# Moving the query norm, the gate product and the block compression in a fused attention step

## The chip, the cores and the metric

The kernel runs on one core of one Trainium2 chip. The metric is the device time of one execution in microseconds. Three runs of the kernel before gave 1822.34, 1824.98 and 1827.28 us; the median is 1824.98.

## What is computed

The reference is a two-layer step of a decoder model for one prompt of 256 tokens and for 8 sequences of 8 new tokens each (320 rows in all, width 2048). Layer 1 is a short convolution with gates. Then one shared product gives keys and values of three branches (compressed, selected, window). Layer 2 is the query layer: it makes queries and three gated branch outputs out of the normalised rows, attends and projects. The part that matters here:

```python
def shared_kv(h, pos, g_kv, w_kv, g_k):
    kv = (rms_norm(h, g_kv) @ w_kv).reshape(B, T, N_BRANCH, 2, N_KV, HEAD_DIM)
    k = rope(rms_norm(kv[:, :, :, 0], g_k[:, None, :]), pos)
    ...
def compress(rows, w_cmp):           # blocks of 64 rows, one weight per row and head
    kvc = jnp.einsum('bnlcgd,lcg->bncgd', blocks, w_cmp)
    ...
def nsa_query(x, pos, g, w_qz, g_q):
    u = rms_norm(x, g) @ w_qz
    q = rope(rms_norm(u[..., :HD].reshape(B, T, N_KV, GRP, HEAD_DIM), g_q), pos)
    z = jax.nn.silu(u[..., HD:4 * HD]).reshape(B, T, N_BRANCH, N_HEADS, HEAD_DIM)
    gate = jax.nn.sigmoid(u[..., 4 * HD:]).reshape(B, T, N_BRANCH, N_HEADS, 1)
    return q, z * gate
```

All inputs and outputs are float32.

## The kernel before

Every wide product is made transposed: 128 output features by 320 rows, in 16 steps over the width (`KT`). Each float32 factor is split into a high part of reduced precision and the rest, and three products (`products`) give the full one. The normalised rows lie in `hn_hi` and `hn_lo`, the weights pass through a ring: SP loads a quarter unit into one of four slots of `wring`, ScalarE casts a granule of two row tiles to `w_hi` (`lead_w`), POOL subtracts to `w_lo` (`rests`, `rest_of`), and TensorE multiplies. `w_hi` and `w_lo` hold four granules. A unit is 256 output features; it is two half units of four granules, and a granule is 12 products (2 output tiles, 2 row tiles, 3 products). `half_unit` waits per granule for `split_out` and, in the first unit of a stage, for the pieces of the normalised rows (`hn_out`). `w_used` counts the granules that TensorE has left.

The stages follow each other: mixing units, output of layer 1, 12 units for keys and values (three loop steps of four units: two of keys, two of values), 8 query units (`U_QUERY` to `U_OUT`), then the main loop of eight steps with the z units and the attention, and the output product.

The five engines run programs of their own, in order, and meet at semaphores; the order of each is written out by hand. What stands around the change:

- TensorE, end of the KV stage: after the last value half unit (n=7 of i=2) the transposes of value half 0 (`turn_v(i * 2, raw, 0)`), then of half 1 (`turn_v(5, sq, 1)`), the gate products (48 output rows, 16 x 3 products, bank 4), the compression products (`w2`, banks 6 and 7), a wait for the exponential `ge_out`, and then the query loop. After each query unit come the sums for the head norm (`head_sums`), one unit late and inside the next; the last ones and the transposes of `pcvT` follow the loop. The main loop begins with a pair of key transposes, `cmp_scores` (which waits for POOL's `stage_sample`) and `z_part(0)`.
- VectorE: `head_norm` of the keys, `v_rows` (copies transposed values out of the banks), `scale_rows(NORM_B, ...)`, which makes eight pieces of two row tiles (two scalings each into a ring of four buffers `hnf_b`, and the subtraction `rest` to `hn_lo` after ScalarE's cast), `v_rows(2, 1)`, the copies `pcK` and `pcvT`, adding one to the gate exponential, then the head norms of the eight query units, at the end the copy `pcV`.
- ScalarE: casts of the weights, `squares` and `root` of the head norms, the casts `lead(NORM_B, ...)` to `hn_hi`, the cast of the gate weights `wg_hi`, the exponential of the gates, the copies to `vts`, and twelve stores of key and value rows in one block; after that the store of the gates.
- POOL: `rests(0, U_QUERY)`, the gate weights' low part `wg_lo`, `rests(U_QUERY, U_OUT)`; the first four z weight splits (`zsplit`), then `stage_sample(0)` after the last rotation (`rope_out`), then the main loop's splits.
- SP: the weight loads, then the first key pages (`key_pages`) and z tiles (`zload`); it waits for `gates_out` before the main loop.

`wg_hi` and `wg_lo` lie in the memory of the first two granules of `w_hi` and `w_lo`; the gate weights `wgt` lie behind the ring's four slots, where the second key page comes later.

## Time and profile before

| | |
|---|---|
| median of three runs | 1824.98 us |
| span of the profiled execution | 1823.9 us |
| TensorE, matmul busy | 1739.7 us, 95% of the span |
| TensorE, weight load busy | 1625.1 us, 89% |
| POOL busy | 1149.1 us, 63% |
| VectorE busy | 867.0 us, 48% |
| ScalarE busy | 689.5 us, 38% |
| DMA | 385.92 MB, 212 GB/s on average |
| chain that ended last | TensorE 75%, POOL 11%, issue 11%, VectorE 2% |

The profile is one execution. Its page gives the span from the first to the last instruction, 1.1 us under the median. Busy times overlap. A row of the timeline has the start in us, the duration in us (for several merged instructions of all of them), the engine, the line of the kernel, the operation, the written and read tensors, and in brackets the idle time before it with what ended it. PE is TensorE, PEld its weight load, DVE is VectorE, ACT is ScalarE, an engine's name with a q is its queue, which issues DMAs. Matmuls overlap their neighbours, so a matmul's distance to the next start is what one costs.

### The profile page before, as it was taken

Reading aid. Unit: us, or ns where it says so; the run is one execution under the profiler, and the core shown is the slowest. Engines: PE = TensorE matmul, PEld = TensorE weight load, DVE = VectorE, ACT = ScalarE, POOL = GpSimd, SP = SyncE. Lnnn points to the kernel's source line nnn. Section 1 sums busy time; section 2 is a strip of 40 time slices with the busy share of each in tenths; the row PEclk is TensorE's granted clock in tenths of the full one; section 3 lists DMA queues with packets and bytes.
Section 4 is the critical chain, followed back from the end, with each engine's and each line's share of the span. In section 5 each row is a group of like instructions: output and inputs, shape, how many; then the busy total and the mean of one; then the engine's idle time right before and its main releaser. Section 6 shows DMA issues by size and latency. Waiting matters only on the chain.

```text
span 1823.9 us, 41903 instructions
## 1 busy us (share of the span) xinstructions
PE 1739.7 (95%) x14517; PEld 1625.1 (89%) x14517; DVE 867.0 (48%) x1124; ACT 689.5 (38%) x1298; POOL 1149.1 (63%) x990
## 2 busy tenths in 40 slices
PE   5999999999999998999899889999999999999798
PEld 2999999999999997999799879888898888888798
DVE  4324214313323116453648955766657566666500
ACT  3333333333334444444444333333333343434333
POOL 1566666666667774777466756665666656665575
PEclk9999999999999999999899989999999999999899
DMA  8587888878874445565465666877677676775453
GB/s 252 161 260 261 264 258 253 260 256 268 268 251 155 150 158 189 191 221 168 137 198 172 194 186 209 249 222 241 215 233 223 202 255 215 251 219 189 142 169 101
DMA packets 274614, 385.92 MB, mean 212 GB/s; under 512 B 18727, under 2 KB 210620, under 8 KB 273980
## 3 DMA queue, kind: packets, MB, share of 16 engines
q1 hardware_dynamic: 269370, 375.53, 64.9%
q10 hardware_dynamic: 5156, 9.39, 1.5%
q8 instruction: 35, 0.57, 0.1%
q14 instruction: 53, 0.43, 0.1%
HBM read 375.46 MB, written 25.90 MB: 220 GB/s over the span
## 4 chain that ended last, share of the span: by engine, by line
PE 75%; issue 11%; POOL 11%; DVE 2%; DMA 0%; ACT 0%; POOLq 0%; SPq 0%; DVEq 0%; ACTq 0%
PE ps L675 67%; POOL w_lo L610 11%; PE ps L679 7%; DVE big L1169 1%; DVE big L1162 0%; DMA big<-in_x_sample 0%; DVE hn_lo L1149 0%; DVE big L1264 0%; POOLq L609 0%; DVE big L1176 0%; DVE big L1265 0%; POOLq L621 0%; ACT big L1664 0%; ACT big L1665 0%; POOL w_hi L616 0%
## 5 line engine op out<-in xcount | busy, mean ns | idle before, releaser
L610 POOL TENSOR_TENSOR w_lo<-wring,w_hi 128x512 fp32r<-128x512 f32 x672 | 912.6, 1364 | 431.2 <-ACT w_hi L1575 366.3
L675 PE MATMUL ps<-hn_hi,w_hi 128*128 128x320 f32 x2960 | 948.1, 320 | 34.9 <-DVE hn_lo L1149 16.7
L675 PE MATMUL ps<-hn_lo,w_hi 128*128 128x320 f32 x2960 | 921.4, 311 | 0.0
L675 PE MATMUL ps<-hn_hi,w_lo 128*128 128x320 f32 x2960 | 921.1, 311 | 0.0
L675 PEld LDWEIGHTS ps<-hn_hi,w_hi 128*128 128x128 f32 x2960 | 561.0, 190 | 63.4 <-issue 50.7
L675 PEld LDWEIGHTS ps<-hn_lo,w_hi 128*128 128x128 f32 x2960 | 561.9, 190 | 1.7 <-issue 0.2
L675 PEld LDWEIGHTS ps<-hn_hi,w_lo 128*128 128x128 f32 x2960 | 561.1, 190 | 0.7
L1575 ACT CAST w_hi<-wring 128x512 fp32r<-128x512 f32 x480 | 295.6, 620 | 542.5 <-PE ps L675 530.8
L616 POOL TENSOR_SCALAR w_hi<-wring 128x512 fp32r<-128x512 f32 x128 | 84.4, 659 | 138.8 <-PE ps L675 82.6
L675 PE MATMUL ps<-big 128*32 128x512 f32 (+7 forms) x1216 | 137.0, 372 | 16.7 <-POOL big L638 10.7
L318 ACT COPY big<-ps 128x512 f32<-128x512 f32 x160 | 86.9, 590 | 160.4 <-PE ps L679 159.1
L675 PEld LDWEIGHTS ps<-big 128*32 128x32 f32 (+3 forms) x1216 | 78.7, 134 | 44.9 <-issue 30.1
L1199 DVE TENSOR_TENSOR big<-big,ps 128x512 f32<-128x512 f32 x8 | 5.5, 688 | 234.0 <-PE ps L675 234.0
L679 PE MATMUL ps<-ident,big 128*128 128x128 f32 (+4 forms) x569 | 101.1, 290 | 13.2 <-DMA big<-in_x_sample 9.2
L1328 DVE RECIPROCAL big<-big 128x640 f32<-128x640 f32 x24 | 99.7, 4153 | 0.8
L679 PEld LDWEIGHTS ps<-ident,big 128*128 128x128 f32 (+4 forms) x569 | 67.7, 141 | 33.6 <-issue 14.1
L610 POOL TENSOR_TENSOR w_lo<-big,w_hi 128x512 fp32r<-128x512 f32 x64 | 91.7, 1432 | 5.3
L679 PE MATMUL ps<-ident,wring 128*128 128x128 f32 x608 | 88.9, 275 | 0.9 <-DVE big L1262 0.9
L616 POOL TENSOR_SCALAR w_hi<-big 128x512 fp32r<-128x512 f32 x64 | 41.6, 651 | 72.3 <-DMA big<-in_w_qz 37.6
L679 PEld LDWEIGHTS ps<-ident,wring 128*128 128x128 f32 x608 | 70.8, 142 | 16.5 <-issue 16.2
L675 PE MATMUL ps<-big,w 128*32 128x128 f32 x2048 | 64.1, 279 | 2.2 <-DVE w L1190 2.2
L1264 DVE RECIPROCAL big<-big 128x640 f32<-128x640 f32 x14 | 58.1, 4153 | 15.6 <-ACT big L1670 15.6
(158 smaller groups left out, 1277.3 us busy)
## 6 DMA issues: line engine op xcount, KB each, us to landing
wring<-in_w_in_a SPq DMA_DIRECT2D x128, 512.0 KB, 5.5
big<-in_cache_kv SPq DMA_DIRECT2D x128, 512.0 KB, 5.5
wring<-in_cache_kv SPq DMA_DIRECT2D x192, 256.0 KB, 3.9
wring<-in_w_qz SPq DMA_DIRECT2D x128, 256.0 KB, 3.9
wring<-in_w_kv SPq DMA_DIRECT2D x48, 512.0 KB, 3.5
wring<-in_w_out_a SPq DMA_DIRECT2D x32, 512.0 KB, 3.2
wring<-in_w_qz SPq DMA_DIRECT2D x32, 512.0 KB, 3.9
wring<-in_state_win SPq DMA_DIRECT2D x64, 256.0 KB, 3.9
```

Of the source, the lines that this page charges most:

```text
L318: ins = copy(KTb[:, g, :], ps[:, bank, :])
L610: nc.gpsimd.tensor_tensor(w_lo[:, h], raw, as_f32(w_hi[:, h]), ALU.subtract).then_inc(split_out, 1)
L616: nc.gpsimd.tensor_scalar(w_hi[:, h], raw, 1.0, 0.0, ALU.mult, ALU.add).then_inc(hi_out, 1)
L675: return nc.tensor.matmul(out, lhsT, rhs, start=start, stop=stop, **kw)
L679: return nc.tensor.transpose(out, in_, ident[0:n, 0:n])
L1169: v.tensor_reduce(ssum[:, bass.ds(q, 1), :].rearrange("p o t -> p (o t)"), xsq[:, bass.ds(q * 4, 4), :].rearrange("p k t -> p t k"), AX.X, ...
L1199: v.tensor_tensor(cpad[:, :, 2:], csb[:, :, 0:NP], ps[:, 2:4, 0:NP], ALU.mult)
L1264: link(v.reciprocal(rs, rs))
L1328: link(v.reciprocal(ezm, ezm))
L1575: s.copy(w_hi[:, g % HS], slot[g // GPS % WS][:, g % GPS * GK:(g % GPS + 1) * GK, :]).then_inc(hi_out, 1)
```

## The change

What the diff does:

- ScalarE's casts to `hn_hi` for the query norm (`lead_b`) are issued inside the last value unit, piece 0 to 3 each followed by a cast of a query weight granule, and pieces 4 to 7 after it in the same way. Each waits until TensorE has left the old piece.
- VectorE runs `scale_rows` right after the last key head norm, with three buffers instead of four; `v_rows(2, 0)` is called inside it, before piece 4.
- TensorE goes from the transposes of value half 0 into the query units. The transposes of value half 1 come after the first query unit, followed by a wait for VectorE's copies. The loop over the two halves of the query stage is unrolled.
- The gate products (now in bank 2), the compression products, and what follows from them stand after the last head sums. `wg_hi` and `wg_lo` are made shortly before.
- ScalarE's copies to `vts` come in the first query unit, its twelve stores in pairs between the casts of units 0 to 2. It also takes over the copies `pcK`, `pcvT` and `pcV` from VectorE, after the exponential of the gates.
- VectorE adds one to the gates after the last head norm; SP instead of ScalarE stores the gates, between the first loads of the main loop, and waits for them to land.
- POOL makes z splits 0 and 1 after the gate products, 2 and 3 after `stage_sample(0)`.

```diff
-        hnf_b = [big[:, a:a + 2 * NT].rearrange("p (k t) -> p k t", t=NT) for a in (HEADS, *range(HEADS + 4 * NT, HEADS + 10 * NT, 2 * NT))]
+        hnf_b = [big[:, a:a + 2 * NT].rearrange("p (k t) -> p k t", t=NT) for a in range(HEADS + 4 * NT, HEADS + 10 * NT, 2 * NT)]
...
             zload(0, 5)
+            sp.wait_ge(gd_out, 1)
+            sp.dma_start(gates_dram, gd[0:GATES]).then_inc(gates_out, 16)
             sp.wait_ge(gates_out, 16)
...
-            rests(0, U_QUERY)
+            rests(0, U_OUT)
             pool.wait_ge(wg_out, 1)
             nc.gpsimd.tensor_tensor(wg_lo, wgt, as_f32(wg_hi), ALU.subtract).then_inc(wg_out, 1)
-            rests(U_QUERY, U_OUT)
...
             def step(i, more):
+                pool.wait_ge(pv_out, 1)
...
-            for n in range(HS):
-                zsplit(0, n)
+            pool.wait_ge(g_full, 1)
+            zsplit(0, 0)
+            zsplit(0, 1)
...
             pool.wait_ge(vts_out, 2)
-            pool.wait_ge(pv_out, 1)
-            pool.wait_ge(gd_out, 1)
-            pool.wait_ge(gates_out, 16)
+            pool.wait_ge(kv_store, 16 * 12)
             pool.wait_ge(x1_store, 16)
             stage_sample(0)
+            zsplit(0, 2)
+            zsplit(0, 3)
...
                         turn_v(i * 2, raw, 0)
-            turn_v(5, sq, 1)
-
-            pe.wait_ge(hv_out, 6)
+            for i in range(2):
+                for n in range(8):
+                    u, half = n // 2, n % 2
+                    if half == 0:
+                        pe.wait_ge(sqr_out, i * 4 + 6 + u + 1)
+                    if i == 0 and n == 2:
+                        pe.wait_ge(vt_out, 3 + 18)
+                    half_unit(i * 32 + (U_QUERY + n) * HALF, 2 * (u % 2), half, NORM_B if u == 0 else 0,
+                              (lambda: head_sums(i * 4 + 6 + u - 1)) if half == 0 and u >= 1 else None)
+                    if i == 0 and n == 1:
+                        turn_v(5, sq, 1)
+                head_sums(i * 4 + 6 + 3)
...
             pe.wait_ge(wg_out, 2)
             for kt in range(KT):
-                if kt % GK == 0:
...
+                last = products(ps[0:GATES, 2, 0:NT], (wg_hi[:, kt, :], wg_lo[:, kt, :]),
+                                (hn_hi[:, kt, :], hn_lo[:, kt, :]), kt == 0, kt == KT - 1)
             last.then_inc(g_full, 1)
 
             pe.wait_ge(w2_done, 2)
             pe.wait_ge(kt_out, 3 + 9)
-            pe.wait_ge(vt_out, 3 + 18)
...
             last.then_inc(pc_full, 1)
-            pe.wait_ge(ge_out, 1)
-
-
-            with pe.Fori(0, 2) as i:
...
-                head_sums(i * 4 + 6 + 3)
             pe.wait_ge(pc_out, 2)
             for g in range(G):
                 last = tr(ps[0:PBK, 6, g * HD:(g + 1) * HD], pcvT[:, g, :])
...
+                    if part == 8:
+                        pe.wait_ge(ge_out, 1)
...
-            def scale_rows(n, gcol, buf):
+            def scale_rows(n, gcol, buf, beside=lambda q: None):
 
                 for q in range(PIECES + 2):
+                    beside(q)
...
                     head_norm(i * 2 + gp, vecT[:, bass.ds(i + 96, 1)], [(kro[:, 2 * gp:2 * gp + 2, :], lambda a: a)], before)
-                v_rows(i, 0)
-            dve.wait_ge(rope_out, 7)
-            scale_rows(NORM_B, 2 * KT, hnf_b)
+                if i == 2:
+                    dve.wait_ge(rope_out, 7)
+                    scale_rows(NORM_B, 2 * KT, hnf_b, lambda q: v_rows(2, 0) if q == 4 else None)
+                else:
+                    v_rows(i, 0)
             v_rows(2, 1)
-            dve.wait_ge(pc_full, 1)
...
-            v.tensor_scalar(gd[0:GATES], gd[0:GATES], 1.0, None, ALU.add).then_inc(gd_out, 1)
...
             link.leave(2)
-            dve.wait_ge(pv_full, 1)
-            v.tensor_copy(pcV.rearrange("p g d -> p (g d)")[0:PBK], ps[0:PBK, 6, :]).then_inc(pv_out, 1)
-            dve.wait_ge(gates_out, 16)
+            dve.wait_ge(ge_out, 1)
+            v.tensor_scalar(gd[0:GATES], gd[0:GATES], 1.0, None, ALU.add).then_inc(gd_out, 1)
...
                 lead_w(i, at, 28, 32)
+                def lead_b(q):
+                    act.wait_ge(*raws(NORM_B)(q))
+                    act.wait_ge(w_used, HS + U_QUERY * HALF - PIECES + q + 1)
+                    lead_piece(q, normed(hnf_b))
                 for tt, (t0, nt) in enumerate(TOK):
                     act.wait_ge(kt_full, i * 3 + tt + 1 + 1)
                     s.copy(kto[0:nt, bass.ds(i, 1), tt, :].rearrange("p o c -> p (o c)"), ps[0:nt, KT_BANKS[tt], :]).then_inc(kt_out, 1)
+                if i == 2:
+                    for q in range(4):
+                        lead_b(q)
+                        lead_w(i, at, 32 + q, 33 + q)
                 act.wait_ge(w_used, (i * 8 + (1 + U_KV + 8)) * HALF)
                 act.wait_ge(hs_full, i * 2 + 2)
                 s.copy(sq, ps[:, 2:4, 0:NT]).then_inc(vr_out, 1)
...
-            act.wait_ge(wg_in, 16)
-            act.wait_ge(w_used, HS + U_QUERY * HALF)
-            s.copy(wg_hi, wgt).then_inc(wg_out, 1)
-            lead(NORM_B, normed(hnf_b), raws(NORM_B))
-            act.wait_ge(g_full, 1)
-            lead_w(0, U_QUERY * HALF, 0, HS)
-            s.activation(gd[0:GATES], ps[0:GATES, 4, 0:NT], ACT.Exp, scale=-1.0).then_inc(ge_out, 1)
-            act.wait_ge(kt_out, 3 + 9)
-            act.wait_ge(vt_out, 3 + 18)
-            s.copy(vts[:, :, 0:2, :], vto[:, 1:3, 0:2, :]).then_inc(vts_out, 1)
-            s.copy(vts[0:NS, :, 2, :], vto[0:NS, 1:3, 2, :]).then_inc(vts_out, 1)
-            for br in range(3):
-                for c, src in ((0, kto), (1, vto)):
...
+            for q in range(4, PIECES):
+                lead_b(q)
+                lead_w(0, U_QUERY * HALF, q, q + 1)
+
+            def store_rows(br, c, src):
+
+                if br < 2:
+                    act.dma_start(rows_p[0, :, 2 * br + c].rearrange("(t p) g d -> p t (g d)", p=P), src[:, br, 0:2, :]).then_inc(kv_store, 16)
+                    act.dma_start(rows_s[:, :, 2 * br + c].rearrange("b t g d -> (b t) (g d)"), src[0:NS, br, 2, :]).then_inc(kv_store, 16)
+                else:
+                    act.dma_start(win_p[0, :, c].rearrange("(t p) g d -> p t (g d)", p=P), src[:, br, 0:2, :]).then_inc(kv_store, 16)
+                    act.dma_start(win_s[:, WIN - T:WIN, c].rearrange("b t g d -> b t (g d)"), src[0:NS, br, 2, :]).then_inc(kv_store, 16)
...
             for i in range(2):
                 at, last = U_QUERY * HALF, i == 1
-                lead_w(i, at, HS, 12)
                 if i == 0:
-                    act.wait_ge(gd_out, 1)
-                    act.dma_start(gates_dram, gd[0:GATES]).then_inc(gates_out, 16)
+                    lead_w(0, at, PIECES, 12)
+                else:
+                    lead_w(1, at, HS, 12)
                 for u in range(4):
+                    if last and u == 3:
+                        act.wait_ge(wg_in, 16)
+                        act.wait_ge(w_used, HS + U_OUT * HALF - 2)
+                        s.copy(wg_hi, wgt).then_inc(wg_out, 1)
                     squares(i * 4 + 6 + u, i * 8 + (1 + U_QUERY + 2 * u + 2), 2 * (u % 2), 18)
                     lead_w(i, at, 8 * u + 12, min(8 * u + 15, 32 if last else 32 + HS))
+                    if i == 0 and u == 0:
+                        act.wait_ge(kt_out, 3 + 9)
+                        act.wait_ge(vt_out, 3 + 18)
+                        s.copy(vts[:, :, 0:2, :], vto[:, 1:3, 0:2, :]).then_inc(vts_out, 1)
+                        s.copy(vts[0:NS, :, 2, :], vto[0:NS, 1:3, 2, :]).then_inc(vts_out, 1)
                     root(i * 4 + 6 + u)
-                    lead_w(i, at, 8 * u + 15, min(8 * u + 20, 32 if last else 32 + HS))
+                    if i == 0 and u < 3:
+                        for c, src in ((0, kto), (1, vto)):
+                            lead_w(i, at, 8 * u + 15 + 2 * c, 8 * u + 17 + 2 * c)
+                            store_rows(u, c, src)
+                        lead_w(i, at, 8 * u + 19, 8 * u + 20)
+                    else:
+                        lead_w(i, at, 8 * u + 15, min(8 * u + 20, 32 if last else 32 + HS))
+            act.wait_ge(g_full, 1)
+            s.activation(gd[0:GATES], ps[0:GATES, 2, 0:NT], ACT.Exp, scale=-1.0).then_inc(ge_out, 1)
+            act.wait_ge(pc_full, 1)
+            s.copy(pcK.rearrange("p g n -> p (g n)"), ps[:, 6, 0:G * PBK]).then_inc(pc_out, 1)
+            s.copy(pcvT[:].rearrange("p g n -> p (g n)"), ps[:, 7, 0:G * PBK]).then_inc(pc_out, 1)
+            act.wait_ge(pv_full, 1)
+            s.copy(pcV.rearrange("p g d -> p (g d)")[0:PBK], ps[0:PBK, 6, :]).then_inc(pv_out, 1)
...
-            act.wait_ge(gates_out, 16)
...
                     s.copy(zgP[:, u], z[:, :, 0:NP])
+                    if u == 0:
+                        act.wait_ge(gates_out, 16)
                     s.copy(zS[:, u, bass.ds(i * 2, 2), :], z[:, :, NP:NT]).then_inc(ze_out, 1)
```

## Rows read from the trace of the kernel before

**Rows 1.** The page: TensorE's busy time, and the costliest groups of POOL and ScalarE.

```profile
PE 1739.7 (95%) x14517; PEld 1625.1 (89%) x14517; DVE 867.0 (48%) x1124; ACT 689.5 (38%) x1298; POOL 1149.1 (63%) x990
...
L610 POOL TENSOR_TENSOR w_lo<-wring,w_hi 128x512 fp32r<-128x512 f32 x672 | 912.6, 1364 | 431.2 <-ACT w_hi L1575 366.3
...
L1575 ACT CAST w_hi<-wring 128x512 fp32r<-128x512 f32 x480 | 295.6, 620 | 542.5 <-PE ps L675 530.8
```

**Rows 2.** Stretch, length, busy us of PE, PEld, DVE, ACT, POOL, clock, DMA, GB/s.

```profile
910.40:918.00 7.60, 7.57 (x35) 7.60 (x36) 1.47 (x3) 2.30 (x2) 1.30 (x2) 0.65 1.02 315
```

**Rows 3.** Timeline of TensorE from the last value half unit to unit 1.

```profile
881.15 0.39 PE L675 MATMUL ps<-hn_hi,w_hi 128*128 128x320 f32 x1
...
888.28 0.82 PE L679 MATMUL ps<-ident,big 128*128 128x128 f32 x6
...
894.18 0.47 PE L675 MATMUL ps<-hn_hi,w_hi 128*48 128x320 f32 x1 [3.35 <-DVE hn_lo L1149]
...
906.02 4.36 PE L675 MATMUL ps<-w,big 128*128 128x2 f32 x32
...
910.43 0.61 PE L675 MATMUL ps<-hn_hi,w_hi 128*128 128x320 f32 x1
...
921.59 0.42 PE L675 MATMUL ps<-hn_hi,w_hi 128*128 128x320 f32 x1 [1.48 <-POOL w_lo L610]
...
932.25 1.24 PE L675 MATMUL ps<-big,ones 128*128 128x320 f32 x4
```

**Rows 4.** Timeline of VectorE: end of the last key head norm, first value copies.

```profile
878.00 1.81 DVE L1275 TENSOR_TENSOR big<-big 128x640 f32<-128x640 f32 x1
...
888.76 1.08 DVE L1283 COPY big<-ps 128x256 f32<-128x256 f32 x3 [8.96 <-PE ps L679]
```

**Rows 5.** Timeline of VectorE and POOL in the norm ahead of the KV stage.

```profile
693.54 0.82 DVE L1149 TENSOR_TENSOR hn_lo<-big,hn_hi 128x640 fp32r<-128x640 f32 x1
...
695.20 0.82 DVE L1149 TENSOR_TENSOR hn_lo<-big,hn_hi 128x640 fp32r<-128x640 f32 x1
...
697.89 0.81 DVE L1149 TENSOR_TENSOR hn_lo<-big,hn_hi 128x640 fp32r<-128x640 f32 x1
...
700.59 0.81 DVE L1149 TENSOR_TENSOR hn_lo<-big,hn_hi 128x640 fp32r<-128x640 f32 x1
...
700.67 3.37 POOL L610 TENSOR_TENSOR w_lo<-wring,w_hi 128x512 fp32r<-128x512 f32 x2 [0.35 <-ACT w_hi L1575]
...
704.32 0.81 DVE L1149 TENSOR_TENSOR hn_lo<-big,hn_hi 128x640 fp32r<-128x640 f32 x1
```

**Rows 6.** Larger stores' issue on ScalarE's queue (min/median/max ns), and a `vts` copy.

```profile
L1714 ACTq DMA_DIRECT2D out<-big x4: 414/1150/1784, 906.3 to 911.0; - x4
...
909.87 1.89 ACT L1707 COPY big<-big 128x2048 f32<-128x2048 f32 x1
```

**Rows 7.** Timeline of TensorE from the last head sums into the main loop.

```profile
1040.08 1.34 PE L675 MATMUL ps<-big,ones 128*128 128x320 f32 x4 [1.39 <-ACT big L1665]
...
1041.27 0.60 PE L679 MATMUL ps<-ident,pcvT 128*4 128x128 f32 x4
...
1042.80 1.09 PE L679 MATMUL ps<-ident,wring 128*128 128x128 f32 x8 [0.93 <-DVE big L1262]
...
1054.62 1.40 PE L675 MATMUL ps<-big 128*128 128x128 f32 x18 [10.74 <-POOL big L638]
...
1061.93 1.07 PE L675 MATMUL ps<-big 128*32 128x512 f32 x8
```

**Rows 8.** Timeline of VectorE: the last rotation, and the copy behind it.

```profile
1049.07 0.82 DVE L1268 TENSOR_TENSOR big<-big,cosT 128x640 f32<-128x640 f32 x1
...
1052.90 0.68 DVE L1316 COPY big<-ps 4x512 f32<-4x512 f32 x1 [0.21 <-DVE big L1275]
```

**Rows 9.** Gate store (KB, us to landing); SP's waits (total, times, longest).

```profile
gates<-big ACTq DMA_DIRECT2D x1, 60.0 KB, 3.5
...
SPq L455 <- PE ps L679: 12.3, 2, 11.0
```

More of the change, by code:

```diff
@@ L833, in _ @@
                         turn_v(i * 2, raw, 0)
-            turn_v(5, sq, 1)
-            pe.wait_ge(hv_out, 6)
+            for i in range(2):
[10 more added lines that the diff above has]
+                head_sums(i * 4 + 6 + 3)
             pe.wait_ge(wg_out, 2)
             for kt in range(KT):
-                if kt % GK == 0:
-                    pe.wait_ge(hn_out, PIECES * (NORM_B - 1) + kt // GK + 1)
-                last = products(ps[0:GATES, 4, 0:NT], (wg_hi[:, kt, :], wg_lo[:, kt, :]), (hn_hi[:, kt, :], hn_lo[:, kt, :]),
-                                kt == 0, kt == KT - 1)
+                last = products(ps[0:GATES, 2, 0:NT], (wg_hi[:, kt, :], wg_lo[:, kt, :]),
+                                (hn_hi[:, kt, :], hn_lo[:, kt, :]), kt == 0, kt == KT - 1)
             last.then_inc(g_full, 1)
@@ L852, in _ @@
             last.then_inc(pc_full, 1)
-            pe.wait_ge(ge_out, 1)
-            with pe.Fori(0, 2) as i:
-                for n in range(8):
-                    u, half = n // 2, n % 2
-                    if half == 0:
-                        pe.wait_ge(sqr_out, i * 4 + 6 + u + 1)
-                    half_unit(i * 32 + (U_QUERY + n) * HALF, 2 * (u % 2), half, NORM_B if u == 0 else 0,
-                              (lambda: head_sums(i * 4 + 6 + u - 1)) if half == 0 and u >= 1 else None)
-                head_sums(i * 4 + 6 + 3)
             pe.wait_ge(pc_out, 2)
```

12 lines of the change are left out of this document (removed).

## The prediction

> **What bounds the kernel now.** The page's engine line comes first: TensorE is busy 95% of the span [rows 1]. So only stretches where TensorE waits, or runs at its lower clock, can give time back. The second view is TensorE's timeline around the one place where it stands still for a reason that the change touches, the end of the KV stage [rows 3]. One half unit of 48 products there runs from 881.15 to 888.28 us, which is 7.13 us or 0.1485 us a product: the full-speed price used below. At 888.28 the transposes of a value half start. Next come a wait of 3.35 us for VectorE's `hn_lo`, the 48 gate products from 894.18 on, which follow the normalised pieces one by one, 32 compression products of 4.36 us, and only at 910.43 the first query product. The first query unit is slow as well: in 910.4 to 918.0 the granted clock was 0.65, between the two levels of 1.2 and 2.4 GHz [rows 2], and by 921.59 TensorE had waited 1.48 us for a split weight tile [rows 3]. The head sums inside unit 1 start at 932.25, after two granules (24 products, 3.56 us) of unit 1. So unit 1 began at 932.25 - 3.56 = 928.69. From the end of the KV products to there 928.69 - 888.28 = 40.4 us go by, for one unit of 96 products that takes 14.26 us at full speed.
>
> The third place is the end of the query stage [rows 7]. The last query product ends at 1040.08 - 1.39 = 1038.69, which I call T0. TensorE then has only head sums, four transposes and a pair of key transposes, and waits 10.74 us, until 1054.62, for POOL's copies, which wait for VectorE's last head norm. This is room for the moved products.
>
> **First seam, after the change.** Gone from between KV and query are 48 gate products, 32 compression products, the wait for `hn_lo` and the wait for the exponential. What stays is the transposes of value half 0 (0.82 us) and unit 0 (2 x 7.13 = 14.26). The transposes of value half 1 move behind unit 0 (0.82 again). After them stands the new wait, `vt_out` at 21: VectorE must empty the three banks before unit 1 starts, and everything on TensorE is queued behind it. In the trace such transposes began at 888.28, the three copies at 888.76, and these took 1.08 [rows 4]: they end 1.56 us after the first transpose, 0.74 after the 0.82. So without further stalls unit 1 begins 0.82 + 14.26 + 0.82 + 0.74 = 16.6 us after 888.28. That is 40.4 - 16.6 = 23.8 us earlier.
>
> **The new supply of normalised rows.** VectorE's head norm ends at 878.00 + 1.81 = 879.8 [rows 4], and raw pieces can be written from there. But low part 2 stands behind `v_rows(2, 0)`, whose transposes TensorE issues only after its last value product. VectorE is back at 888.76 + 1.08 = 889.84, and low part 2 is written 0.81 later, at 890.7 (0.81 from [rows 5]). TensorE starts unit 0 at 889.1 and wants a piece every 12 products, 1.78 us: piece 2 at 892.7, piece 7 at 889.1 + 7 x 1.78 = 901.6. Pieces 3 to 7 each cost VectorE two scalings and one subtraction while POOL splits weights. The nearest rows are those of the KV norm, where the same operations run beside the same splits [rows 5]: low parts start at 693.54, 695.20, 697.89, 700.59 and 704.32, so a piece took 1.66, 2.69, 2.70 and 3.73 us, the longest over two splits that follow each other. At 2.70, piece 7 is there at 890.7 + 5 x 2.70 = 904.2, and TensorE stands 2.6 us; the last piece has no scaling beside it, so about 1 us less. I take a stall of 1.5. Its bounds are 0 (1.66 is under TensorE's 1.78) and 890.7 + 5 x 3.73 - 901.6 = 7.7.
>
> Here the Trainium skill speaks against the change: SBUF — State Buffer, section "Who interferes with whom", has VectorE and GpSimd share one port pair under an exclusive lock. What that would do here in full force is rival 2. The trace agrees in kind, by the growth from 1.66 to 3.73 [rows 5].
>
> ScalarE's part has more room: high pieces 0 to 3 and the first four query weight tiles are written during the last value unit, each needing only granules that TensorE has left. Pieces 4 to 7 alternate with weight tiles, each after VectorE's scaling, so the stall above covers them.
>
> **Stores and the `vts` copies on ScalarE.** In the trace twelve stores are issued in one block; one of the larger kind takes 0.41 to 1.78 us, median 1.15 [rows 6], and TensorE's 1.48 us wait came behind that block. Now six pairs lie between casts. A cast may run once TensorE leaves the tile four granules back, and its split is wanted three granules later: 3 x 1.78 = 5.3, less 0.62 for the cast and 1.36 for the split [rows 1], leaves 3.3 us. A pair at the median, 2.3 us, fits; two of the longest, 3.56, miss by 0.3. The `vts` copies, 1.89 us for the large one [rows 6] and some 1.0 for the half as wide one, now stand ahead of a square root and the first pair; if all falls together, 2.9 + 2.3 misses 3.3 by 1.9. Bounds 0 and 1.9 + 5 x 0.3 = 3.4; I take 0.5, nearer to the median row.
>
> **Second seam.** Added after T0 on TensorE are 7.13 us of gate products and 4.36 of compression. From the rows [rows 7]: T0 + 1.39 wait for the squares + 1.34 head sums + 7.13 + 4.36 + about 0.93 for ScalarE to empty two banks (as long as the wait for an engine at 1042.80) + 0.60 transposes + 1.09 key pair = T0 + 16.84, or 1055.5 on the old clock. The old first sample product came at 1054.62. The other path is VectorE's: its rotation ended at 1052.90 - 0.21 = 1052.7 [rows 8]. It no longer copies `pcV` before POOL starts (0.68 and a handover, about 0.9 saved). But POOL now does two splits right after the gate products, beside the rotation's five operations of 0.82 each [rows 8]; one such operation took 1.81 in the KV stage [rows 4]. So this path moves by -0.9 to 5 x 0.99 - 0.9 = +4.1; its middle is 1.6 late, 1056.2. TensorE's own is 0.9 late. I take their middle, 1.2. Against it, TensorE no longer idles 10.74 us first: from 1054.62 to the first scores at 1061.93 took 7.31 us; a sample product block of 1.40, two z parts of 1.78 and a key pair of 1.09 make 6.05 at full speed, so 1.26 comes back. Net 0. Bounds -2.2 and +5, the latter if VectorE's path takes its 4.1 and nothing comes back.
>
> The other moved parts are hidden. `wg_hi`'s cast and `wg_lo` lie beside the last two granules (3.56 us before T0). Z splits 0 and 1 lie in what was the 10.74 us wait, splits 2 and 3 behind POOL's copies; TensorE wants split 2 only after two z parts, a key pair and the scores. The wait for `wg_out` holds SP's second key load, and all behind it, some 4 us, while TensorE does the moved products; without that cover the 4 us would be on the path.
>
> **Sum.** 23.8 - 1.5 - 0.5 + 0 = 21.8 us. The profiled span, 1823.9, would become 1802.1; the median of the runs shown is 1824.98, 1.1 above that span, so the median becomes 1803.2. In the main loop only three waits are new (`pv_out` on POOL, `ge_out` before z part 8, `gates_out` in the first exponential), each on work that is done long before it is asked for; TensorE bounds that loop, so the shift is kept to the end.
>
> **Rivals.** (1) VectorE starves TensorE: each piece costs 3.73 [rows 5], the stall is 7.7 instead of 1.5, and the time 1809.4. For it: POOL splits through most of unit 0. Against it: two other pieces took 2.7. Chance 12%.
>
> (2) The same in full force: each of a piece's three operations waits out a whole split of 1.36 [rows 1], 1.66 + 4.08 = 5.74 a piece, the stall 890.7 + 5 x 5.74 - 901.6 = 17.8, the time 1819.5. Against it: no piece in [rows 5] took over 3.73. Chance 2%. This is the lock of the skill's page, met by every operation.
>
> (3) The tail takes gain back: TensorE is granted half speed over gate and compression products, 7.13 + 4.36 again = 11.5, so the second seam costs about 10 us: 1813. For it: the 1.39 us wait just ahead. Against it: TensorE works unbroken before that. Chance 7%.
>
> (4) The change does less than it says: nothing is ready before `v_rows(2, 0)`, and all eight pieces come after 889.84. At 1.66 the first is there at 891.5, 2.4 us after 889.1; at 2.70 the last at 911.4, 9.8 late: 1804 to 1811.5. Against it: VectorE is free from 879.8. Chance 6%.
>
> (5) Slower: SP's queue. SP itself now waits for `gd_out`, writes the gates and waits until they have landed, with z tile 6, key page 5 and every later load behind it. In the trace SP waited 11.0 us there for TensorE to free page 5's slot, and the gates took 3.5 us to land [rows 9]. After the change `gd_out` and z tile 5 come at about 1057.5, the landing at 1061, and the slot is free at 1055.8 + 1.40 + 1.78 + 1.09 = 1060.1: one us late, before a load that is wanted several us later. It ends slower once the landing comes some 28 us later than that, 22 for the gain and 6 for this room; with a landing of 35 us more, 1832. Nothing in the trace lands so late. Chance 3%.
>
> **How the numbers follow.** The forecast, 1803.2, has 70%, with a range of its own of 1798.5 to 1807. The low end is no stall and half of the tail's best, 1803.2 - 1.5 - 0.5 - 1.1 = 1800.1, and some of the 2.6 us by which the shown runs fall below their median. For 8 in 10 the range goes to 1810.5, which takes in rival 1 and most of (4). A measurement can tell about 0.3%, 5.5 us, from no change. Rival (5) is slower, and (2) lies on the bound: faster 0.95, within 0.02, slower 0.03.
>
> **What would show it.** Right: the first query product 1 us after the last value product; waits on `hn_lo` in unit 0 of 1 to 2 us in all; gate products right after the last head sums, at full clock; the first sample product at its old distance from T0 or 1 to 2 us more. Wrong: waits on `hn_lo` of over 5 us (1, 2), the lower clock after T0 (3), all scalings behind `v_rows` (4), SP idle past the time when page 5's slot is free (5).

## The result and the profile after

The changed kernel took 1809.92 us (median of 4 runs, 1808.88 to 1813.74), the kernel before beside it 1825.45 (1822.34 to 1827.28): a ratio of 0.992 with a 95% interval of 0.9907 to 0.9933. Run again later, it took 1806.35 (1805.08 to 1808.09) against 1824.82: 0.9901, 0.9885 to 0.9918. So it is faster by 15.5 to 18.5 us, where 21.8 were forecast; both medians lie over the forecast's 1803.2 and in the wide range to 1810.5; the first lies over the 1807 at which the forecast's own range ends. The profiled span fell from 1823.9 to 1808.2.

Three rows of the changed kernel's page answer to [rows 1]. TensorE's busy time hardly moved; what went is mostly idle time.

```profile
span 1808.2 us, 41856 instructions
PE 1736.8 (96%) x14517; PEld 1623.1 (90%) x14517; DVE 874.0 (48%) x1121; ACT 678.3 (38%) x1292; POOL 1159.1 (64%) x990
L612 POOL TENSOR_TENSOR w_lo<-wring,w_hi 128x512 fp32r<-128x512 f32 x672 | 918.0, 1372 | 418.4 <-ACT w_hi L1573 352.1
```

**First seam.** TensorE's timeline of the changed kernel from the transposes of value half 0 to the first product of unit 1: the first query product, and those rows that wait (it answers to [rows 3]):

```profile
889.19 0.82 PE L682 MATMUL ps<-ident,big 128*128 128x128 f32 x6
889.76 0.39 PE L678 MATMUL ps<-hn_hi,w_hi 128*128 128x320 f32 x1
...
897.48 0.41 PE L678 MATMUL ps<-hn_hi,w_hi 128*128 128x320 f32 x1 [0.43 <-POOL w_lo L612]
...
900.15 0.39 PE L678 MATMUL ps<-hn_hi,w_hi 128*128 128x320 f32 x1 [0.66 <-DVE hn_lo L1150]
...
902.92 0.39 PE L678 MATMUL ps<-hn_hi,w_hi 128*128 128x320 f32 x1 [0.77 <-DVE hn_lo L1150]
...
906.60 0.82 PE L682 MATMUL ps<-ident,big 128*128 128x128 f32 x6
908.19 0.38 PE L678 MATMUL ps<-hn_hi,w_hi 128*128 128x320 f32 x1 [0.78 <-issue]
```

Unit 1 starts 19.0 us after the transposes, where it took 40.4: 21.4 us gained, 2.4 short of the 23.8 without stalls. The first three waits make 1.86 of the 2.4; a part of the rest is the start after each of them (897.48 to 897.73 is 0.25 us, not 0.15). The wait for the banks, 0.78, is the forecast's 0.74. The granted clock in 891.8 to 908.0 was 1.00, so the slow first unit of [rows 2] is gone too.

**Between the seams** the kernel lost time. From unit 1 to T0 (the end of the last query product, 1021.51 - 1.39 = 1020.12) it took 111.9 us, 110.0 before. The row is in TensorE's timeline of the changed kernel, at the head sums of query unit 3; the same wait was 1.91 us before, at 976.25:

```profile
957.61 2.42 PE L678 MATMUL ps<-big,ones 128*128 128x320 f32 x4 [3.71 <-ACT big L1663]
```

**Second seam.** TensorE's timeline of the changed kernel behind T0 (it answers to [rows 7]):

```profile
1021.51 1.34 PE L678 MATMUL ps<-big,ones 128*128 128x320 f32 x4 [1.39 <-ACT big L1663]
1022.45 0.55 PE L678 MATMUL ps<-hn_hi,w_hi 128*48 128x320 f32 x1
...
1029.71 3.98 PE L678 MATMUL ps<-w,big 128*128 128x2 f32 x32
1034.02 1.01 PE L682 MATMUL ps<-ident,pcvT 128*4 128x128 f32 x4 [0.34 <-ACT pcvT L1747]
1034.83 1.91 PE L682 MATMUL ps<-ident,wring 128*128 128x128 f32 x8
1037.19 1.40 PE L678 MATMUL ps<-big 128*128 128x128 f32 x18 [0.45 <-POOL big L639]
1038.52 0.64 PE L678 MATMUL ps<-hn_hi,w_hi 128*128 128x320 f32 x1
...
1045.19 1.07 PE L678 MATMUL ps<-big 128*32 128x512 f32 x8
```

The first sample product comes at T0 + 17.07, the forecast's 17.1. But the first scores come at T0 + 25.07; they came at T0 + 23.24. The key pair takes 1.91 instead of 1.09, and z part 0, which starts at 1038.52, 3.36 instead of 1.78. The windows view of the changed kernel has the reason in its third column from the end, the granted clock: 0.50, the lower level (1.2 GHz).

```profile
1032.80:1043.00 10.20, 9.41 (x53) 8.24 (x53) 4.55 (x10) 1.92 (x6) 9.67 (x15) 0.50 0.47 135
```

**The account.** From the transposes of value half 0 to the first scores took 1061.93 - 888.28 = 173.65 us before and 156.00 after: 17.65 gained (21.4 - 1.9 - 1.8). In the second profile of the changed kernel it took 155.82. So for this kernel the stretch repeats within 0.2 us, and it is the measure used below. What follows it, to the end of the span, took 762.0 us before, 763.0 after, and 760.3 in the second profile: whole times of one kernel differ by more than the effects sought here.

### The profile page after: what moved, and what is told of

Its sections match the earlier page's. It is cut to its first block, busy times and chain, and to the rows that moved or that the text cites. A ratio compares the mean times of both kernels' runs of the same rounds, so it can differ in the third digit from the quotient of the medians.

```text
span 1808.2 us, 41856 instructions
## 1 busy us (share of the span) xinstructions
PE 1736.8 (96%) x14517; PEld 1623.1 (90%) x14517; DVE 874.0 (48%) x1121; ACT 678.3 (38%) x1292; POOL 1159.1 (64%) x990
## 4 chain that ended last, share of the span: by engine, by line
PE 72%; POOL 13%; issue 11%; DVE 2%; DMA 1%; ACT 0%; POOLq 0%; SPq 0%; ACTq 0%; DVEq 0%
PE ps L678 65%; POOL w_lo L612 12%; PE ps L682 7%; DMA wring<-in_w_qz 1%; DVE big L1171 1%; DMA big<-in_x_sample 0%; DVE big L1164 0%; DVE hn_lo L1150 0%; DVE big L1326 0%; POOLq L611 0%; POOL w_hi L618 0%; DVE big L1178 0%; DVE big L1384 0%; POOLq L623 0%; DVE big L1389 0%
## 5 line engine op out<-in xcount | busy, mean ns | idle before, releaser
L678 PE MATMUL ps<-hn_hi,w_hi 128*128 128x320 f32 (+1 forms) x2960 | 946.0, 320 | 32.0 <-DVE hn_lo L1150 13.2
L678 PE MATMUL ps<-hn_hi,w_lo 128*128 128x320 f32 (+1 forms) x2960 | 919.0, 310 | 0.0
L678 PE MATMUL ps<-hn_lo,w_hi 128*128 128x320 f32 (+1 forms) x2960 | 918.9, 310 | 0.0
L678 PEld LDWEIGHTS ps<-hn_hi,w_hi 128*128 128x128 f32 (+1 forms) x2960 | 559.3, 189 | 59.6 <-issue 50.5
L678 PEld LDWEIGHTS ps<-hn_lo,w_hi 128*128 128x128 f32 (+1 forms) x2960 | 559.9, 189 | 1.9 <-issue 0.2
L678 PEld LDWEIGHTS ps<-hn_hi,w_lo 128*128 128x128 f32 (+1 forms) x2960 | 559.1, 189 | 0.4
L618 POOL TENSOR_SCALAR w_hi<-wring 128x512 fp32r<-128x512 f32 x128 | 90.0, 703 | 138.0 <-PE ps L678 80.5
```

The source lines that it names most:

```text
L618: nc.gpsimd.tensor_scalar(w_hi[:, h], raw, 1.0, 0.0, ALU.mult, ALU.add).then_inc(hi_out, 1)
L678: return nc.tensor.matmul(out, lhsT, rhs, start=start, stop=stop, **kw)
```

## The experiments

The theory ahead of the runs: three terms were mis-sized. The pieces come late by VectorE and POOL; the stores, now spread over units 0 to 2, meet SP's traffic and make weights late; and the two-column compression products bring the clock down. Each had a rival.

**Where `v_rows` stands.** The diff is that of `vrows_first`; `vrows_last` has `q == 8`, behind the last piece.

```diff
-                    scale_rows(NORM_B, 2 * KT, hnf_b, lambda q: v_rows(2, 0) if q == 4 else None)
+                    scale_rows(NORM_B, 2 * KT, hnf_b, lambda q: v_rows(2, 0) if q == 0 else None)
```

> The changed kernel with VectorE's copies of value half 0 ahead of the first normalised piece instead of ahead of piece 4, so that no piece of the query norm is written during the last value unit; the gate and compression products stay at the end. Theory (the early start is needed, as in the fourth rival of the prediction): the first piece comes 2 to 3 us after TensorE could start, and pieces at 1.7 to 2.9 us each then hold it back: 4 to 10 us of waits on hn_lo instead of 1.4, unit 1 starts 22 to 28 us after the last value product instead of 19.0, and the time is 1813 to 1819. Rival (the gain is that of the moved products alone, and the order of the norm matters little): waits under 3 us, unit 1 after 19 to 21 us, the time 1810 to 1812.

> The changed kernel with VectorE's copies of value half 0 behind piece 7's scaling instead of ahead of piece 4. Theory: the 1.9 us that TensorE still stands in query unit 0 (0.43 for a weight tile, 1.43 for hn_lo) come from the place of these copies, which hold low part 2 and all behind it until the last value product is done. Then the waits on hn_lo are under 0.3 us and unit 1 starts 17 to 17.5 us after the last value product instead of 19.0; the time is 1 to 2 us under 1809.9. Rival: VectorE and POOL blocking each other sets the pace of the pieces wherever the copies stand (three of the eight scaling pairs took 3.1 us instead of 1.0); then waits of 1 to 2 us stay.

`vrows_first`: 1816.63 us, ratio 0.995 (0.9934 to 0.9966). From the transposes to unit 1 took 26.9 us instead of 19.0. So writing pieces early is worth 7.9 us; the other 13.5 of the 21.4 come with the moved products. The size was as expected, the form not: waits for `hn_lo` stayed at 1.8 us in all, and a wait of 4.59 for `w_lo` came, since ScalarE casts the weight tiles behind the pieces; a second of 0.71 followed, and from 893.3 to 900.1 TensorE ran at the low clock. `vrows_last`: 1808.78 us, 0.99 (0.9873 to 0.9928), and the first seam's waits unchanged (0.42, 0.67, 0.77, 0.78). There its rival held: the place of `v_rows` behind piece 4 costs nothing.

**POOL's splits made small**, for query units 0 and 1; most of the low weights of these units are then not written. The diff shows the subtraction in `rest_of` and the one that the run has in its place.

```diff
-nc.gpsimd.tensor_tensor(w_lo[:, h], raw, as_f32(w_hi[:, h]), ALU.subtract)
+nc.gpsimd.tensor_tensor(w_lo[:, g % HS, :, 0:8], raw[:, :, 0:8], as_f32(w_hi[:, g % HS, :, 0:8]), ALU.subtract)
```

> POOL's subtractions for the weight tiles of query units 0 and 1 cover 16 columns of a tile row pair instead of 512; ScalarE's casts, VectorE's pieces and TensorE's products stay (the rest of the low weights is left stale). In the changed kernel a pair of scalings beside a split took 3.08 to 3.10, without one 1.00, and the first seam ran 19.0 us from the last value product to unit 1, 2.4 over the 16.6 without stalls: waits of 0.43 for w_lo, 0.66 and 0.77 for hn_lo, and 0.78 for the banks. Theory: POOL's splits hold VectorE up. Then the pairs take 1.0 throughout, no wait for hn_lo or w_lo is over 0.3, and the seam takes 16.6 to 17.3. Rival: the pieces go by ScalarE's alternation of piece and weight casts, or by v_rows between them: waits for hn_lo stay at 1.2 or more in all, the seam stays over 18.3.

VectorE's timeline, the pairs of scalings of two pieces in the changed kernel, and then four in a row in `small_splits`:

```profile
894.54 1.00 DVE L1164 SCALAR_TENSOR_TENSOR big<-big,vecT 128x320 f32<-128x320 f32 x2
895.46 0.81 DVE L1150 TENSOR_TENSOR hn_lo<-big,hn_hi 128x640 fp32r<-128x640 f32 x1
896.20 3.08 DVE L1164 SCALAR_TENSOR_TENSOR big<-big,vecT 128x320 f32<-128x320 f32 x2
```

```profile
892.55 1.00 DVE L1169 SCALAR_TENSOR_TENSOR big<-big,vecT 128x320 f32<-128x320 f32 x2
...
894.21 1.00 DVE L1169 SCALAR_TENSOR_TENSOR big<-big,vecT 128x320 f32<-128x320 f32 x2
...
895.87 1.00 DVE L1169 SCALAR_TENSOR_TENSOR big<-big,vecT 128x320 f32<-128x320 f32 x2
...
897.54 1.00 DVE L1169 SCALAR_TENSOR_TENSOR big<-big,vecT 128x320 f32<-128x320 f32 x2
```

With the splits small every pair takes 1.00, a piece comes every 1.66 us, and no wait for `hn_lo` is left. In the changed kernel POOL's splits of 895.24 to 898.93 lay over the pair of 3.08. So the theory holds for the pieces. The seam itself took 17.8 us (one run), between the two expectations, because of one wait of 1.16 for POOL at 899.41. POOL's timeline of `small_splits` shows what it waited for:

```profile
894.91 4.44 POOL L631 TENSOR_TENSOR w_lo<-wring,w_hi 128x16 fp32r<-128x16 f32 x1 [3.40 <-ACT w_hi L1578]
```

Half of these small splits take 0.22 us or less. This one took 4.44, and VectorE was busy without a gap all through it; it ended as VectorE's first gap came (899.27 to 899.33). So the hold seems to go both ways: in this run VectorE's chain held up POOL. The rule of the Trainium skill that the prediction named (SBUF — State Buffer, "Who interferes with whom") agrees in kind with both. VectorE is held, but some pairs between splits are not, so a piece costs 1.66 to 3.7 and not 5.74.

**What made the head sums of unit 3 late.** ScalarE's timeline of the changed kernel ahead of that wait:

```profile
951.39 0.62 ACT L1573 CAST w_hi<-wring 128x512 fp32r<-128x512 f32 x1 [1.24 <-DMA wring<-in_w_qz]
...
954.65 0.62 ACT L1573 CAST w_hi<-wring 128x512 fp32r<-128x512 f32 x1 [1.49 <-DMA wring<-in_w_qz]
...
956.27 0.69 ACT L1662 COPY big<-ps 128x640 f32<-128x640 f32 x1
```

The copy and the squares stand behind casts that wait 1.24 and 1.49 us for weights. In 936 to 954 SP copies a 2016 KB window from memory to memory, and ScalarE's stores are on the way. The DMA view of this stretch, its issues (KB each, median us to landing):

```profile
wring<-in_w_qz SPq DMA_DIRECT2D x5, 512.0 KB, 9.7
out<-in_state_win SPq DMA_DIRECT2D x1, 2016.0 KB, 13.1
out<-big ACTq DMA_DIRECT2D x2, 512.0 KB
```

Before, around the copy of the same window (954 to 972), the weights landed in 4.7 us and the copy in 10.0; no store was there. `no_window_copy` leaves out one of eight copies, that of this stretch, and makes the next one behind the query loop (first part of the diff); `stores_late` moves the stores to units 4 to 6 (second part).

```diff
-                window_copy(i + 6)
...
-                    if i == 0 and u < 3:
+                    if last and u < 3:
```

> The changed kernel without the copy of one sequence's window rows that SP issues between the two halves of the query weights; that copy is left out (the rows of sequence 6 are not written), the next one is issued behind the loop as before. In the changed kernel TensorE stood 3.71 us before the head sums of query unit 3, against 1.91 in the kernel before, after ScalarE had waited 1.24 and 1.49 us for weight loads. Theory: the key and value stores, now spread over units 0 to 2, meet this 2 MB copy, and the weight loads behind it land late (median 10.8 us). Then without the copy ScalarE waits for no weight load there, the wait before the head sums is 1.9, and unit 1 to the last query product takes 110.0 us instead of 111.9. Rival: ScalarE is late because it issues the stores itself between its casts; then the wait stays at 3 to 4 us. Total about 2 us less or none, too little for one time to tell.

> The changed kernel with the six pairs of stores in query units 4 to 6 instead of 0 to 2, all else equal. Theory (stores and window copy collide): no waits for weight loads in units 0 to 3, the wait before the head sums of unit 3 is back at 1.9 us, unit 1 to the last query product takes 110.0 us, and the time is some 2 us under the changed kernel's 1809.9. Rival (issuing stores between casts costs ScalarE the time wherever they stand): the wait of 1.9 stays in unit 3, but as much or more is lost in units 4 to 6, so unit 1 to the last product still takes about 112 us and the time is 1810.

Without that copy the wait before the head sums was 2.30 us, the low clock after it was gone, and no cast waited for weights (1804.4 us, one run); unit 1 to T0 took 108.9 instead of 111.9. With the stores later the wait was 2.32, again with no cast waiting (1807.16, ratio 0.9901, 0.9884 to 0.9919); here the low clock behind it stayed, 3.4 us long, and unit 1 to T0 took 110.4. So neither of the two transfers alone makes a cast wait; together they cost 1.4 us of waiting. The theory's 1.9 did not come back. What stays, 2.3, is another engine's: in `no_window_copy` ScalarE's copy waits for VectorE's head norm of the unit before.

```profile
953.13 0.69 ACT L1663 COPY big<-ps 128x640 f32<-128x640 f32 x1 [0.30 <-DVE big L1268]
```

**What brings the clock down behind T0.** The diff is that of `comp_wide`; `comp_first` puts the compression's lines, as they are, ahead of the gate products, and ScalarE's two copies ahead of the exponential.

```diff
-            for c, src in ((0, kto), (1, vto)):
-                for tt in range(2):
-                    for g in range(G):
-                        last = mm(ps[:, 6 + c, g * PBK + 2 * tt:g * PBK + 2 * tt + 2], src[:, 0, tt, g * HD:(g + 1) * HD], w2[:, c, g, :])
+            for c in range(2):
+                for kt in range(5):
+                    last = products(ps[0:GATES, 6 + c, 0:NT], (hn_hi[:, kt, 0:GATES], hn_lo[:, kt, 0:GATES]),
+                                    (hn_hi[:, kt, :], hn_lo[:, kt, :]), kt == 0, kt == 4)
```

> In place of the 32 compression products of two columns stand 30 products of 320 columns, made of the normalised rows with themselves (the compressed rows are left out); at full speed they take 30 x 0.1485 = 4.46 us, much what the 32 took (3.98). In the changed kernel the granted clock was low from 1032.8 to 1043.0, beginning 3.1 us after the first narrow product, and the first scores came at T0 + 25.07 (T0 the end of the last query product). Theory: to the clock, the run of two-column products is like standing still, and so the 1.26 us that the prediction wanted back did not come. Then wide products in their place leave the clock high to the scores: no low stretch in T0 + 5 to T0 + 25, sample product at T0 + 16.5, scores about T0 + 22.5, and the time some 2.6 us under the changed kernel's 1809.9, about 1807. Rival: the clock falls for the waits and small transposes that come after (0.34 and 0.45 us of waiting): low stretch from about T0 + 13 as before, scores at T0 + 25, time 1809.5 to 1811.

> The compression products run ahead of the gate products instead of behind them; nothing else moves. Theory (the narrow products bring the clock down): the low stretch comes about 7 us earlier, from T0 + 5 to 6, and lies over the gate products; sample product at T0 + 19 to 21, time 1809 to 1813. Rival (the waits and small transposes after the compression bring it down): ScalarE empties the compression's banks beside the gate products, the wait of 0.34 us is gone, the clock stays high, sample product at about T0 + 16.3 and scores at T0 + 22.5, time about 1807.

`comp_wide` has no low clock from T0 to the scores: its windows row for the stretch of above has 1.00. The sample product came at T0 + 17.10 and, in spite of a wait of 1.21 for POOL, the scores at T0 + 22.49 (1807.94 us, 0.9907, 0.9891 to 0.9924).

```profile
1032.80:1043.00 10.20, 8.65 (x78) 6.98 (x78) 4.44 (x13) 3.40 (x10) 9.58 (x15) 1.00 0.49 137
```

`comp_first`: 1812.8 us, 0.9931 (0.9914 to 0.9947). The low clock moved with the narrow products, to 1024.8 to 1028.3 over the gates, 3.4 us long, and again to 1038.5 to 1041.9 behind a wait. But its sample product, at T0 + 19.74, was late chiefly for another cause: POOL's first z splits wait for the gates, which came later, and TensorE waited 3.65 us for POOL. So the narrow products bring the clock down here; that they do it alone is not shown. Where they followed full-width products without any wait (`best2`, below), it stayed up over head sums and gates.

How long it stays low varies, with the same 32 products at the same place: 10.2 us in both profiles of the changed kernel, in `vrows_last` and in `no_window_copy`; 6.8 in `stores_late` and `vrows_first`; 3.4 in `small_splits`. TensorE's timeline of `small_splits` has the first scores at T0 + 22.46 (T0 is 1017.28 there):

```profile
1034.36 0.87 PE L683 MATMUL ps<-big 128*128 128x128 f32 x18 [0.84 <-POOL big L644]
...
1039.74 1.06 PE L683 MATMUL ps<-big 128*32 128x512 f32 x8
```

That is as early as with the wide products. So the narrow products cost the seam up to 2.6 us, in this run next to nothing, and what sets the length of the low clock is not shown.

**POOL's order in the tail.** The edit also has SP store the gates before it loads z tile 5 (not in the cut shown).

```diff
-            pool.wait_ge(g_full, 1)
-            zsplit(0, 0)
-            zsplit(0, 1)
...
             stage_sample(0)
+            pool.wait_ge(g_full, 1)
+            zsplit(0, 0)
+            zsplit(0, 1)
```

> POOL makes its copies for the first sample product before z splits 0 and 1, instead of after them, so no split runs beside VectorE's last rotation; SP stores the gates before it loads z tile 5. In the changed kernel the rotation's two half wide operations took 1.14 and 1.79 and its two subtractions 2.05 together, where the splits ran; 0.82, 0.82 and 0.83 without. Theory: the splits hold VectorE up by about 2.5 us, so the rotation ends about T0 + 13.5 instead of T0 + 16.1; but TensorE's own chain ends at T0 + 16.6, so the sample product comes only 0.45 earlier, and z part 0 then waits about 0.5 for its split: scores within 0.5 of T0 + 25.07, time 1809 to 1811. Rival: the VectorE path sets the end of this seam after all: scores 1.5 to 2.5 earlier, 1807 to 1808.5.

The rotation ended at T0 + 13.58, as expected, and its half-wide operations took 0.82 each, where the splits had made them 1.14 and 1.79 (both VectorE's timeline; the changed kernel first):

```profile
1030.91 1.14 DVE L1271 TENSOR_TENSOR big<-big,sinT 64x640 f32<-64x640 f32 x1
1032.06 1.79 DVE L1272 TENSOR_TENSOR big<-big,sinT 64x640 f32<-64x640 f32 x1
```

```profile
1030.87 0.82 DVE L1271 TENSOR_TENSOR big<-big,sinT 64x640 f32<-64x640 f32 x1
1031.70 0.82 DVE L1272 TENSOR_TENSOR big<-big,sinT 64x640 f32<-64x640 f32 x1
```

The sample product came 0.55 earlier, but the scores at T0 + 23.01, 2.06 earlier: the size of the rival, by another way. The low clock ended 3.4 us sooner (1032.5 to 1039.3). That POOL's order did this is not shown: the low clock was as short in `stores_late`, with the order of the changed kernel and a wait of 1.29 us before the sample product, and shorter still in `small_splits`. Only the 0.55 can be put down to the order. The time, 1808.61 (0.9895, 0.9876 to 0.9915), can't tell this apart.

**Versions meant to be faster.** The diff is the heart of `sums_inside`; with it ScalarE casts unit 4's weights four granules further ahead. `best` adds `stores_late` and `stage_first`, `best2` adds `stage_first` and puts the compression ahead of the last `head_sums`.

```diff
-                              (lambda: head_sums(i * 4 + 6 + u - 1)) if half == 0 and u >= 1 else None)
+                              (lambda: head_sums(i * 4 + 6 + u - 1)) if half == 0 and (u >= 1 or i) else None)
...
-                head_sums(i * 4 + 6 + 3)
+                if i:
+                    head_sums(i * 4 + 6 + 3)
```

> In the changed kernel the head sums of query unit 3 stand between units 3 and 4 on TensorE, and waited 3.71 us for ScalarE's squares (957.61), with the granted clock low from 957.7 to 961.1. Here they run inside unit 4 after its second granule, as those of all other units do, and ScalarE casts unit 4's weights as far ahead as elsewhere. Theory (the wait is that of the squares alone, behind late weight casts): it is gone and nothing takes its place; U1 to T0 goes from 111.9 to 107 to 108.5, the time to 1805 to 1806.5. Rival (the late weight loads set the pace): TensorE waits for split weight tiles inside units 3 and 4 instead, 2 us or more, U1 to T0 110 or more, time 1808 to 1810.

> Three edits in one: head sums of query unit 3 inside unit 4 (sums_inside), the twelve stores in units 4 to 6 (stores_late), POOL's copies ahead of z splits 0 and 1 (stage_first). Theory (each cost found stands by itself): 3.7 to 5.4 us from the wait before the head sums and its low clock, which the later stores alone would have cut by 1.4 (not added again), and 1 to 2 from the tail: 1802.5 to 1805.5, faster than both kernels. Rival (the gains overlap, or the later stores meet the tail): 1806 to 1808.5.

> sums_inside and stage_first together, and the compression products ahead of the last head sums, where sums_inside left TensorE waiting 2.58 us for ScalarE's squares (and best 3.17, both for VectorE's head norm of the unit before); ScalarE empties their banks ahead of the exponential. Theory (VectorE's chain of head norms is the bound there, so products ahead of it are nearly free): compression fills the wait, the last head sums start at T0 + 3.7 to 4 without a wait, the sample product comes at T0 + 17 to 17.5 (T0 + 18.84 in sums_inside), bound by the rotation, the first scores at T0 + 22.5 to 24; 1 to 2 us under sums_inside, 1804 to 1806.5, and 3 to 5 under the changed kernel on the same chip. Rival: the narrow products bring the clock down over head sums and gates, and VectorE's chain starts later: sample product at T0 + 19 or more, no gain over sums_inside.

> The changed kernel itself, once more, beside best2 on one chip, since the gains still to be told are a few us where single runs of one kernel spread by 2.5 us to either side. If what the traces show between the seams is real, it is slower than best2 by 3 to 5 us; the waits are those of the first profile: 0.4 w_lo, 0.65 and 0.77 hn_lo in the first seam, 3 to 4 us before the head sums of unit 3, low clock over the first sample product. Rival: the waits there vary from run to run, and both come out within 1.5 us.

From the transposes to the first scores, `sums_inside`, `best` and `best2` took 151.78, 151.42 and 151.82 us: 4.0 to 4.6 less than the changed kernel. The wait before unit 3's head sums is gone and only waits of up to 0.46 us for weight tiles came there; unit 1 to T0 took 108.1 in `sums_inside`. A part came back at T0, where VectorE's chain of head norms is the next bound; ScalarE's timeline of `best`:

```profile
1017.58 0.69 ACT L1663 COPY big<-ps 128x640 f32<-128x640 f32 x1 [2.65 <-DVE big L1268]
```

In `best2` the compression filled this wait and the sample product came at T0 + 16.3, but the scores at T0 + 24.8, not the 22.5 to 24 expected; a wait of 3.22 for POOL and a low clock stood between. None of the three is shown to beat the changed kernel in time: 1806.73 (ratio 0.9914, 0.9898 to 0.9931), 1806.72 (0.9912, 0.9898 to 0.9925) and 1807.51 us (0.9906, 0.9889 to 0.9922), and on the chip of `best2` the changed kernel took 1806.35. `best` came out where its rival had it (1806 to 1808.5), `best2` over its 1804 to 1806.5. Changed kernel and `best2` came out as the last rival had it, within 1.5 us, but not for its reason: the changed kernel's waits were the same again (0.43, 0.66, 0.76, and 3.80 before the head sums). Some of the 4 us is lost right behind. In `best`, `best2`, `stage_first` and `small_splits` TensorE waits 1.95 to 2.65 us at 1060.8 to 1064.2, in `best2` and `small_splits` with 3.4 us of low clock, which neither profile of the changed kernel shows; TensorE's timeline of `best2`:

```profile
1062.53 0.66 PE L682 MATMUL ps<-ident,wring 128*128 128x128 f32 x2 [2.65 <-issue]
```

It is a transpose of key pages from the ring, so they are the likely cause; the trace names none, and it was not tested. `sums_inside` doesn't show this wait, and what follows the first scores took 763.2 there; `best2`'s took 768.9. So how the rest of these 4 us goes stays open, under a spread of 760.3 to 763.0 for one kernel.

## Why the prediction missed its size

**First seam: right, short by 0.9.** Its steps came as told but for the size of one: first query product right behind the value transposes, pieces from VectorE before `v_rows`, full clock in unit 0, `vt_out` at 0.78. The term for late pieces was 1.5; it measured 2.4, inside its bounds 0 to 7.7, and `small_splits` shows the mechanism told, VectorE's scalings held beside POOL's splits. Rivals 1, 2 and 4 did not happen. Rival 4's case was made by hand (`vrows_first`, 26.9 us): 10.3 over 16.6, just above its 2.4 to 9.8.

**Stores and `vts` copies: the first step that failed.** The term was 0.5; the stretch that it stands for lost 1.9. Of this the stores make 1.4 (3.71 against the 2.3 us of waiting without the collision); 0.4 is VectorE's head norm, for which the prediction had no term (2.3 against 1.91 before). The size lies inside the bounds (0 to 3.4), the mechanism was not the one costed. The prediction priced the time that a store takes on ScalarE's queue against the room of a cast. Those issues took 0.37 to 0.69 us a piece, and behind each of the last two pairs ScalarE idled about 0.5 us. What cost was the transfer itself: the stores moved from a block into units 0 to 2, their last pairs met the window copy, the weights landed in 9.7 us, the casts were late, and squares that stand behind the casts were late for head sums on TensorE. [Rows 6] show issue times only; where the transfers would lie against SP's copy was never asked.

**Second seam: half right.** The sample product's place, T0 + 17.1, came out, in part by luck. TensorE's chain ended at T0 + 16.62, where 16.84 was added up, but errors cancel in it: the key pair ran at the low clock (1.91, not 1.09), while the wait for ScalarE (0.34, not 0.93) and the compression were shorter than told. POOL's copies came 0.45 later, so VectorE's path sets the place; its estimate was T0 + 17.5, and the forecast took the middle of the two. The second step that failed is "TensorE no longer idles 10.74 us first, so 1.26 comes back". The compression was priced at its duration alone (4.36 taken, 3.98 measured at the start of the stretch); what followed ran at the low clock for 10.2 us, and instead of 0 net the seam lost 1.8: from the sample product to the first scores took 8.00, where 7.31 had been before and 6.05 was forecast. It is rival 3 in kind, at another place: the gates ran at full clock, the key pair and z part 0 did not. Two figures of that working are off as well. The 1.40 that it takes for a sample product block at full speed was read at the low clock; at 1.00 the block took 0.87 (`comp_wide`). And the upper bound of 5 should be 4.1 by its own condition.

**The rest.** Rival 5 did not happen: SP stored the gates at 1039.54 and issued page 5 from 1044.56 on, and no wait of TensorE points there. The sum by measured terms is 23.8 - 2.4 - 1.9 - 1.8 = 17.7 us instead of 21.8; 15.7 came out between the two profiled spans, because the changed kernel's profile starts the stretch 0.9 later (889.19 against 888.28) and spends 1.0 more behind it, both of the size by which equal kernels differ here.

## What to carry to other kernels

When transfers move, ask which others run at the new place, and who stands behind the loads that this delays; the time of the issue was the small part here. A wait that disappears may have been a cover: the head sums' wait here gave VectorE's head norms their slack, and with it gone they were the next bound. Do not count on a clock that comes back with the work when the work that fills the gap is much narrower than that around it: here 30 wide products kept the clock and 32 narrow ones did not. And compare several runs before you put the end of a low clock down to an edit.

## What was unexpected of the hardware

The 32 two-column products kept TensorE busy for 3.98 us, and yet the clock fell 3.1 us after the first of them, to 0.50 for 10.2 us; 30 products of 320 columns in their place left it at 1.00. With the same narrow products the low clock lasted 3.4 us in one run and 6.8 in others. A split of 128x16 on POOL, 0.22 us elsewhere, took 4.44 beside VectorE's unbroken chain. Weight loads of 512 KB took 9.7 us to land instead of 4.7 when a 2016 KB copy and stores of 512 KB ran beside them, and the copy took 13.1 instead of 10.0; leaving out the copy brought them to 4.5, moving the stores away only to 6.9, and both were enough that no cast waited.
